# Values of four halo groups in separate columns of one PSUM bank, copied out once

## The edit

Halo group G sums its values in columns 128 G to 128 G + 127 of bank 7, and the four groups are copied out in step 8 by one instruction on ACT (even heads) and one on DVE (odd heads). The counts of both semaphores are lowered by three for all that follows, and the wait ahead of a halo group's piece is gone. heads_out loses its halo case, and halo_heads_out is new.

```diff
--- before.py
+++ after.py
@@ -118,6 +118,8 @@
         PV_AT[_u + 4 + _i] = (_g, _part)
     OUT_AT[_u + 4 + len(_parts)] = _g
 ATT_STEPS = max(OUT_AT) + 1
+HALOS_OUT_AT = max(u for u, g in OUT_AT.items() if g < HALO_GROUPS)
+OUT_AT = {u: g for u, g in OUT_AT.items() if g >= HALO_GROUPS}
 SUMS_AT = N_ATT - 8
 
 
@@ -664,6 +666,10 @@
                         if w["group"] >= 2:
                             act.wait_ge(s_pv, w["group"] - 1)
                         act.activation(pT[w["group"] % 2][:, 0:4, w["hh"], :], psum[:, 4 + c % 2, :].rearrange("p (b q) -> p b q", b=4), ACT.Copy).then_inc(s_pca, 1)
+                    if u == HALOS_OUT_AT:
+                        act.wait_ge(s_pv, HALO_GROUPS)
+                        src, dst = halo_heads_out(psum, oT, 0)
+                        act.activation(dst, src, ACT.Copy).then_inc(s_oa, 1)
                     if u in OUT_AT:
                         G = OUT_AT[u]
                         act.wait_ge(s_pv, G + 1)
@@ -709,8 +715,8 @@
 
                 for j in range(UNITS):
                     if j == 1:
-                        act.wait_ge(s_ov, N_GROUPS)
-                        act.wait_ge(s_oa, N_GROUPS)
+                        act.wait_ge(s_ov, N_GROUPS - HALO_GROUPS + 1)
+                        act.wait_ge(s_oa, N_GROUPS - HALO_GROUPS + 1)
                         act.wait_ge(s_wxr, RT)
                         act.activation(mix_sq[:], oT[:], ACT.Square).then_inc(s_msq, 1)
                     for p in STEP_PASSES[j]:
@@ -893,14 +899,15 @@
                             pe.wait_ge(s_pca, LAST_OF[G] + 1)
                             pe.wait_ge(s_pcv, LAST_OF[G] + 1)
 
-                            if G >= 1:
-                                pe.wait_ge(s_oa, G)
-                                pe.wait_ge(s_ov, G)
+                            if G >= HALO_GROUPS:
+                                pe.wait_ge(s_oa, G - HALO_GROUPS + 1)
+                                pe.wait_ge(s_ov, G - HALO_GROUPS + 1)
                         w = ATT[LAST_OF[G]]
                         many = PER_KV if G >= HALO_GROUPS else 1
                         for b in range(b0, b1):
                             v_b = v_tok[:, w["kb"] + b if b < 3 else WIN // P + b - 3, w["kv"] * HEAD:(w["kv"] + 1) * HEAD]
-                            mm = pe.matmul(psum[0:HEAD, 7, 0:many * P], v_b, pT[G % 2][:, b, 0:many, :], start=(b == 0), stop=(b == KEY_BLOCKS - 1))
+                            at = G * P if G < HALO_GROUPS else 0
+                            mm = pe.matmul(psum[0:HEAD, 7, at:at + many * P], v_b, pT[G % 2][:, b, 0:many, :], start=(b == 0), stop=(b == KEY_BLOCKS - 1))
                         if b1 == KEY_BLOCKS:
                             mm.then_inc(s_pv, 1)
 
@@ -962,8 +969,8 @@
 
                         pe.wait_ge(s_pca, N_ATT)
                         pe.wait_ge(s_pcv, N_ATT)
-                        pe.wait_ge(s_oa, N_GROUPS)
-                        pe.wait_ge(s_ov, N_GROUPS)
+                        pe.wait_ge(s_oa, N_GROUPS - HALO_GROUPS + 1)
+                        pe.wait_ge(s_ov, N_GROUPS - HALO_GROUPS + 1)
                     for p in STEP_PASSES[j]:
                         gate_products(p)
                         if p == STEP_PASSES[j][-1] and j + 1 < UNITS:
@@ -1247,10 +1254,14 @@
                         v.did(dve.reciprocal(inv_sum[:, c:c + 1], inv_sum[:, c:c + 1]))
                         v.settle()
                         dve.tensor_scalar(prob[c % 2][:], prob[c % 2][:], inv_sum[:, c:c + 1], None, ALU.mult).then_inc(s_pn, 1)
+                    if u == HALOS_OUT_AT:
+                        dve.wait_ge(s_oa, 1)
+                        src, dst = halo_heads_out(psum, oT, 1)
+                        dve.tensor_copy(dst, src).then_inc(s_ov, 1)
                     if u in OUT_AT:
                         G = OUT_AT[u]
 
-                        dve.wait_ge(s_oa, G + 1)
+                        dve.wait_ge(s_oa, G - HALO_GROUPS + 2)
                         src, dst = heads_out(psum, oT, G, 1)
                         dve.tensor_copy(dst, src).then_inc(s_ov, 1)
                     if SUMS_AT + 1 < u <= SUMS_AT + 1 + TAPS:
@@ -1490,15 +1501,15 @@
 
 def heads_out(psum, oT, G, odd):
 
-    g = G % N_KV
-    rows = slice(odd * HEAD, (odd + 1) * HEAD)
-    if G >= HALO_GROUPS:
-        blk = (G - HALO_GROUPS) // N_KV
-        src = psum[0:HEAD, 7, :].rearrange("p (a s q) -> p a s q", s=2, q=P)[:, :, odd, :]
-        return src, oT[rows, 2 * g:2 * g + 2, 1 + blk * P:1 + (blk + 1) * P]
-    side = G // N_KV
-    src = psum[0:HEAD, 7, 0:P].rearrange("p (a s e) -> p a s e", s=2, e=32)[:, :, odd, 0:1]
-    return src, oT[rows, 2 * g:2 * g + 2, side * (EXT - 1):side * (EXT - 1) + 1]
+    blk, g = divmod(G - HALO_GROUPS, N_KV)
+    src = psum[0:HEAD, 7, :].rearrange("p (a s q) -> p a s q", s=2, q=P)[:, :, odd, :]
+    return src, oT[odd * HEAD:(odd + 1) * HEAD, 2 * g:2 * g + 2, 1 + blk * P:1 + (blk + 1) * P]
+
+
+def halo_heads_out(psum, oT, odd):
+
+    src = psum[0:HEAD, 7, :].rearrange("p (d t s e) -> p d t s e", d=2, t=RT, s=2)[:, :, :, odd, 0]
+    return src, oT[odd * HEAD:(odd + 1) * HEAD, :, ::EXT - 1].rearrange("p t d -> p d t")
```

## What the kernel has to compute

```python
s_loc = where(mask, einsum('bnqhgd,bnkhd->bnhgqk', qb, kb) * scale, NEG_INF)  # 3 blocks of 128 keys
s_ctx = einsum('bnqhgd,blhd->bnhgql', qb, kc) * scale                         # 256 context keys
p = softmax(concatenate([s_loc, s_ctx, s_sink], -1))
o = einsum(p_loc, vb) + einsum(p_ctx, vc)    # 8 query heads of 64, 2 key/value heads
```

## Where the time went without the edit

| what | value |
|---|---|
| median of three runs | 746.89 us (744.5 to 747.52) |
| the profiled execution's own time | 743.61 us |
| its span (slowest core, core 2) | 741.8 us |
| spans of the 8 cores | 737.5 to 741.8 us |
| mean granted TensorE clock of the cores | 0.886 to 0.900 |
| PE busy | 589.4 us (79%) |
| DVE busy | 454.9 us (61%) |
| ACT busy | 322.6 us (43%) |
| POOL busy | 221.8 us (30%) |

### Profiler output for the unedited kernel

One profiled execution on the slowest core, in us unless ns is written; L12 is line 12 of the kernel. 1 busy time (PEld: TensorE's weight loads), 2 busy tenths in 40 slices (PEclk: granted clock), 3 DMA queues, 4 the chain that ended last, 5 costly groups with the idle time before them and its releaser, 6 DMA issues.

```text
span 741.8 us, 9312 instructions; the slowest of 8 cores (737.5 to 741.8 us)
## 1 busy us (share of the span) xinstructions
PE 589.4 (79%) x3578; PEld 498.2 (67%) x3578; DVE 454.9 (61%) x856; ACT 322.6 (43%) x515; POOL 221.8 (30%) x98
## 2 busy tenths in 40 slices
PE   3554899855667899968589996779499999999993
PEld 1223899754554356746477874457389999999993
DVE  2588265211646705867887777486846776677765
ACT  4413352433434317553444466512254455554532
POOL 0144331224000003414141221304055555555520
PEclk9855799897989899979799999589589999999997
DMA  8990428572300033514153533932045666666611
GB/s 260 327 317 2 142 73 268 171 175 76 147 1 0 1 113 126 185 58 163 51 178 140 178 114 91 310 110 83 31 143 170 186 188 194 175 195 180 191 32 57
DMA packets 23820, 103.90 MB, mean 140 GB/s; under 512 B 2400, under 2 KB 6496, under 8 KB 19936
## 3 DMA queue, kind: packets, MB, share of 16 engines
q1 hardware_dynamic: 21728, 94.91, 41.0%
q10 hardware_dynamic: 2048, 8.40, 3.6%
HBM read 99.09 MB, written 1.05 MB: 135 GB/s over the span
## 4 chain that ended last, share of the span: by engine, by line
PE 54%; DVE 17%; DMA 9%; ACT 7%; issue 6%; POOL 4%; SPq 2%; ACTq 0%; DVEq 0%; POOLq 0%
PE psum L1021 16%; PE psum L923 9%; PE psum L1034 8%; PE psum L850 6%; DMA wmod<-in_w_mod 6%; PE psum L903 3%; DMA win_raw<-in_w_in 3%; DVE gated_input L1300 2%; PE psum L991 2%; DVE x_own L1121 2%; PE psum L946 2%; PE psum L804 2%; POOL scan_input L529 2%; POOL gated_input L522 1%; DVE row_max L1238 1%
## 5 line engine op out<-in xcount | busy, mean ns | idle before, releaser
L548 POOL TENSOR_TENSOR stream_lo<-stream_raw,stream_hi 128x1024 fp32r<-128x1024 f32 x44 | 105.4, 2413 | 123.1 <-ACT stream_hi L736 93.9
L1021 PE MATMUL psum<-h_hi,stream_hi 128*128 128x258 f32 x352 | 101.5, 288 | 8.1 <-DVE h_lo L1445 8.0
L1021 PE MATMUL psum<-h_hi,stream_lo 128*128 128x258 f32 x352 | 100.5, 285 | 0.0
L1021 PE MATMUL psum<-h_lo,stream_hi 128*128 128x258 f32 x352 | 100.4, 285 | 0.0
L923 PE MATMUL psum<-x_unit,wxr 128*128 128x256 f32 x448 | 98.5, 381 | 0.5 <-issue 0.5
L923 PEld LDWEIGHTS psum<-x_unit,wxr 128*128 128x128 f32 x448 | 84.5, 190 | 16.9 <-issue 5.7
L850 PE MATMUL psum<-h_own_hi,win_hi 128*128 128x258 f32 (+4 forms) x176 | 59.3, 337 | 29.6 <-POOL win_lo L494 17.4
L522 POOL TENSOR_TENSOR gated_input<-gated_input,xc 128x1024 f32<-128x1024 f32 (+1 forms) x11 | 27.3, 2478 | 184.7 <-ACT gated_input L683 184.7
L1462 DVE TENSOR_TENSOR act<-silu_gate,conv_val 128x256 f32<-128x256 f32 x22 | 44.7, 2034 | 50.5 <-ACT silu_gate L779 50.4
L1021 PEld LDWEIGHTS psum<-h_hi,stream_hi 128*128 128x128 f32 x352 | 67.6, 192 | 9.7 <-issue 8.7
L946 PE MATMUL psum<-xc,gate_w 128*128 128x256 f32 (+1 forms) x176 | 49.5, 435 | 30.3 <-issue 14.2
(11 more groups left out here) (249 smaller groups left out, 1237.5 us busy)
## 6 DMA issues: line engine op xcount, KB each, us to landing
stream_raw<-in_stream SPq DMA_DIRECT2D x66, 512.0 KB, 4.0
wmod_rest<-in_w_mod SPq DMA_DIRECT2D x8, 2048.0 KB, 9.7
wmod<-in_w_mod SPq DMA_DIRECT2D x4, 2048.0 KB, 25.7
win_raw<-in_w_in SPq DMA_DIRECT2D x14, 512.0 KB, 5.2
x_tokens<-in_x_tokens ACTq DMA_DIRECT2D x7, 1024.0 KB, 7.0
x_unit<-in_x_units SPq DMA_DIRECT2D x7, 1024.0 KB, 5.7
gate_w<-in_gates SPq DMA_DIRECT2D x11, 512.0 KB, 4.2
x_own<-in_x_own SPq DMA_DIRECT2D x4, 1046.0 KB, 12.7
```

What stands on the lines that cost most here:

```text
L548: nc.gpsimd.tensor_tensor(s_lo[c][:], s_raw[raw_at(n)][:], s_hi[c][:].bitcast(F32), ALU.subtract).then_inc(s_slo["pool"], 1)
L1021: mm = pe.matmul(psum[:, bank, 0:EXT], w_part[c][:, kt, :], x_part[:, kt, :], start=(kt == 0 and w_part is s_hi and x_part is h2_hi), stop ...
```

## Timing with the edit

Run time went down by 1.5%.

| | median | runs |
|---|---|---|
| before | 745.69 us | 4 (744.34 to 747.52) |
| with the change | 734.68 us | 4 (733.54 to 736.31) |

The ratio is 0.9852, with a 95% interval of 0.9817 to 0.9888: 11.0 us faster, in an interval of 8.4 to 13.6. The forecast was 10.6 us and 736.3 us, from the median of 746.9 us that three runs gave before; with a fourth run it is 745.69. The experiments ran on three other chips, where many cores had a lower clock in the stages behind the attention and took up to 505 us there in place of 472, so that only some of them have a ratio; the others are judged by stretches of the attention.

A forecast was written before the change was run, and what follows sets the result against it. It took PE's waits for copies out in attention steps 5 to 7, and the low clock with them, as the bound: 7.6 + 3.0 = 10.6 us, so 746.9 - 10.6 = 736.3 us, range 732.0 to 742.3.

The forecast's parts named there:

- The wait is on the path, and the round ahead of the copies is its length: Attention steps 5 to 7: PE's value piece waits 2.54 us each for copies standing behind a whole three-engine round.
- Three steps in 8.52 us: Attention, row maximum of step 5 to that of step 8: 8.52 us instead of 19.13, saving 10.6 us.
- 7.6 us of stalls and 3.0 of clock: Same three steps, saving split: three stalls of 2.54 us, plus two slow steps at 1.5 us more each.
- The rest moves up by the same amount: Everything after the attention starts from its end, so the full 10.6 us carries to the kernel's end.
- The two wider copies at nothing: Step 8's two copies out, four groups wide: no change taken, at most 0.58 us each.
- Rival B: Attention steps 5 to 8: stalls go but clock stays low; saving at worst 4.6 us, 742.3 us; chance 0.13.
- its milder form: Dense matmuls on three or more cores bring the clock to 13/16: steps take 10.5 us, saving 8.6; no separate chance.
- C: Rival, attention loop: the wait only changes its name, saving 1.2 us, 745.7 us, no measurable change; chance 0.05.
- D: Rival, stages behind the attention: clock granted differently, some 30 us more at low clock, slower at 751 us; chance 0.02.

The follow-up runs named there:

- filler experiment: Kernel before, with PE running five constant matmuls while waiting in steps 5, 6 and 7; ratio 0.9955 to the kernel before, steps 5 to 8 in 15.97 to 15.99 us.

## Review

### Why the prediction was right, and where it was off

- *The wait is on the path, and the round ahead of the copies is its length.* Right, and shown both ways: with the wait back on another semaphore the stall is 2.30 us, with the number of copies restored and no wait nothing returns but 0.35 us.
- *Three steps in 8.52 us.* Measured: 8.47 to 8.49 on every core. The two limits that I named, PE's own list and ACT's copy, are seen in the rows: 2.74 where PE sets the pace, 2.99 in step 6, where the transposes start 0.68 us after ACT's copy (197.14 to 197.82).
- *7.6 us of stalls and 3.0 of clock.* The filler experiment measures the second term at 3.2 us, so the first is 15.98 - 8.48 = 7.5. Only two slow steps behind three stalls is what core 2 had before: behind the first stall its piece still ran at high clock, as on all eight cores.

  ```profile
  198.66 1.28 PE L903 MATMUL psum<-probT,v_tokens 128*64 128x128 f32 x10 [2.54 <-DVE attention_out L1255]
  ```

  That the slow steps would go with their stalls was argued from a rule in the prediction (the Trainium skill, "TensorE: Matmul & The Clock Gate", section "HAM oscillation — how this bites in real kernels"); the trace agrees, PEclk 1.00 with PE kept busy and the waits in place. The page tells it of longer waits, for a DMA; here stalls of 2.05 to 2.54 us brought a low clock, but not behind each of them.
- *The rest moves up by the same amount.* Right for the 472 us behind the attention. The rest of the attention was 0.6 us longer in the mean of the cores, 0.1 and 0.6 in two further profiles; beside a spread of over 3 us between cores that may be nothing. But I had treated the clock as a matter of the three steps. It fell in the rest of the loop as well (PEclk 0.85 to 0.94), and in the version with ACT's copies first, whose idle times are shorter, it did not. By the trace the change is worth 10.1 us, by the runs 11.0, with an interval that holds both; that the forecast of 10.6 lies between them to half a microsecond is in part luck.
- *The two wider copies at nothing.* Right: 0.17 us for 64x8 against 0.16 for 64x2. But step 8's pair of copies itself costs 1.1 us of DVE waiting for ACT, which I had listed as unchanged and not looked at.
- *Rival B, low clock in the unblocked steps, and its milder form, the rule of the Trainium skill on three busy cores of a die ("TensorE: Matmul & The Clock Gate", section "Seeing it yourself"):* not seen in steps 5 to 8, where PEclk was 1.00 while PE was busy for 8.38 of 8.47 us. That the trace disagrees with the 13/16 holds for the first chip only. Behind the attention the rows of the third chip show PEclk 0.81 on core 0 with PE busy for 20.00 of 20 us, which agrees with the page's figure, and 1.00 in the same stretch on core 2 of the same die. The page has the whole die slowed; here the measurement decides. *C and D:* not seen.

### What to carry to other kernels

When an in-order engine waits for something small at the end of a neighbour's step, price the whole list ahead of that instruction and not the instruction: 0.3 us of copies cost 2.5 us three times. Before changing a layout to remove such a wait, try moving the instruction to the first place in the list at which its input is ready; here that alone gave all but 0.5 us of what the separate columns gave, and applied to all groups it gave more. And count the clock with the stall: an idle TensorE was often paid for again, in slow matmuls behind it, 3.2 us for three stalls of 2.5. When a ratio is larger than the stretches explain, compare cores of the same granted clock.

### What the runs showed of the hardware that I had not expected

- With the idle times of the whole loop shortened, PEclk was 1.00 in it, and the eight cores of one profile agreed to 0.01 us (47.63 or 47.64). In a second profile one core of eight had 0.97 and 49.28 us.
- A granted clock of 0.81 over 20 us in which PE was busy throughout, on core 0 and not on core 2 of one die. The profiles of before and after on the first chip show 1.00 on all eight cores in the same stage (600 to 660 us).
- The same stall costs different cores different amounts: one stall of 2 us cost 2.1, 3.7 or 5.0 us on the cores of one execution. At high clock throughout, the eight cores agree to 0.02 us, so a spread between cores in a short stretch of the attention was here a sign of low clock.
- Copies of a few elements follow one another quickly. Four ACT copies of 64x2 took 0.33 us, where a single one takes 0.16.
